# Moving the low-half weight subtraction of the first stages from VectorE to GpSimd, with PSUM copies and small loads reordered

## The diff under test

The `wlo` of units 1, 2, 4 and of 5 to 11 is written by GpSimd instead of VectorE; VectorE keeps units 0 and 3. GpSimd does units 5 to 11 after its wait for the stores of the memory keys and values (`mkv_out`) and the two memsets behind it. VectorE copies all eight `x` tiles out of PSUM, where ScalarE copied every second one. Four small loads (page table, bias, router weights, router bias) are issued by GpSimd at its start instead of after unit 4. SyncE issues the convolution weights' loads earlier, ahead of the waits for units 0 and 1.

```diff
@@ SyncE
             load_whole(1, a["w_mem_kv"][0], NMEM)
-            e.wait_ge(w_lo, 1)
-            load_whole(0, a["w_mem_kv"][1], 0)
-            e.wait_ge(w_lo, 2)
-            load_whole(1, a["w_mem_kv"][1], NMEM)
             taps = a["conv_w"][0].rearrange("j (f p) -> (j f) p", p=P)
             for i in range(2):
                 e.dma_start(crow[0:93, i, :], taps[93 * i:93 * i + 93, :]).then_inc(cw_in, 16)
+            e.wait_ge(w_lo, 1)
+            load_whole(0, a["w_mem_kv"][1], 0)
             e.wait_ge(u_zero, 1)
             for s in range(PH):
                 e.dma_start(crow_raw[5 - s:5 - s + CW, s * NG * SUB:(s + 1) * NG * SUB], a["conv_w"][0][:, FN * P:])\
                     .then_inc(cw_in, 16)
+            e.wait_ge(w_lo, 2)
+            load_whole(1, a["w_mem_kv"][1], NMEM)
@@ GpSimd
             e.tensor_copy(future[:, :], cst[:, 2, :]).then_inc(const_ready, 1)
+            e.dma_start(ptab[:, :], a["page_table"].rearrange("(o b) g -> o (b g)", o=1)).then_inc(small_in, 16)
+            e.dma_start(bias[:, :, :], row_broadcast(a["sb_bias"], [[0, B], [1, NH]])).then_inc(small_in, 16)
+            e.dma_start(wr[:, :, :], a["w_router"][0].rearrange("(k p) e -> p k e", p=P)).then_inc(small_in, 16)
+            e.dma_start(br[:, :], row_broadcast(a["b_router"], [[1, E]])).then_inc(small_in, 16)
             e.wait_ge(const_ready, 16)
@@ GpSimd
+            for g in (1, 2, 4):
+                e.wait_ge(w_lo, g)
+                lo_of(g)
             e.wait_ge(w_lo, U_IN + 1)
-            e.dma_start(ptab[:, :], a["page_table"].rearrange("(o b) g -> o (b g)", o=1)).then_inc(small_in, 16)
-            e.dma_start(bias[:, :, :], row_broadcast(a["sb_bias"], [[0, B], [1, NH]])).then_inc(small_in, 16)
-            e.dma_start(wr[:, :, :], a["w_router"][0].rearrange("(k p) e -> p k e", p=P)).then_inc(small_in, 16)
-            e.dma_start(br[:, :], row_broadcast(a["b_router"], [[1, E]])).then_inc(small_in, 16)
             e.wait_ge(mkv_out, 64)
             e.memset(ubn[:, :, 0:PAST], 0.0).then_inc(u_zero, 1)
             e.memset(ubp[:, :, :, 0:LEAD], 0.0).then_inc(u_zero, 1)
+            with e.Fori(0, 3) as i:
+                for j in range(2):
+                    lo_of_at(U_IN + j + 1, i, 2)
+            lo_of(U_OUTA)
...
                 if n == WSLOTS + 5:
-                    e.wait_ge(w_lo, U_OUTA + 1)
                     lo_of(U_OUTA + 1)
@@ ScalarE
             mem_high(1)
-            x_tiles(1, 4)
             hi_of(2)
...
-            x_tiles(5, KD)
             e.wait_ge(x_step, X_SS)
@@ VectorE
-                for k in range(k0, k1, 2):
+                for k in range(k0, k1):
                     copy_out(TP_X + k, x[:, k, 0:TP], ps[:, bank(TP_X + k), :])
...
-            weights_low(1)
             mem_tile(0)
             mem_tile(1)
             x_tiles(0, 4)
             mem_low(1)
             mem_tile(2)
-            weights_low(2)
             x_tiles(4, 6)
...
-                if k == 4:
-                    weights_low(U_IN)
-            weights_low(U_IN + 1)
             copy_out(TP_CW, cwT[:, :, :].rearrange("p j f -> p (j f)"), ps[:, bank(TP_CW), 0:CW * FS])
...
-                conv_taps(5)
-                weights_low(U_IN + p + 2)
-                conv_taps(8)
+                conv_taps(13)
             state_columns()
```

More of the change, by code:

```diff
@@ L896, in mem_high @@
                      .then_inc(hm_hi, 1)
-            def x_tiles(k0, k1):
-                for k in range(k0, k1, 2):
-                    f = TP_X + k
-                    e.wait_ge(tp_done, f + 1)
-                    e.activation(x[:, k, 0:TP], ps[:, 6 + f % 2, :], ACT.Copy).then_inc(tp_free[f % 2], 1)
             def norm_high(k):
```

## What the kernel has to compute

```python
def mem_kv_projection(mem, g_mem, w_mem_kv):
    ks, vs = [], []
    for layer in range(DEPTH):                       # 2 layers, mem is 256 x 1024
        kv = rmsnorm(mem, g_mem[layer]) @ w_mem_kv[layer]
        mk, mv = jnp.split(kv, [MEM_WIDTH], axis=-1)
        ...

h = rmsnorm(x, prm['g_pre_mix'][layer])
proj = h @ prm['w_in_a'][a]                          # 1024 -> 768 + 768 + 256
ga, gb, qm = jnp.split(proj, [N_CONV_CH, 2 * N_CONV_CH], axis=-1)
u = ga * jax.nn.sigmoid(gb)
u_ext = jnp.concatenate([conv_prev[a], u], axis=1)
new_conv.append(u_ext[:, -(CONV_WIDTH - 1):])
o_main = conv_module_tail(u_ext, ...)                # depthwise, 31 taps, then layer norm and silu
```

## Where the time went without the edit

| | before |
|---|---|
| median of 3 executions | 1870.9 us |
| lowest, highest | 1870.68, 1872.75 us |
| profiled execution: time | 1870.68 us |
| profiled execution: span | 1868.9 us |
| mean granted TensorE clock | 0.947 |
| PE busy | 1703.2 us (91%) |
| DVE busy | 950.4 us (51%) |
| ACT busy | 732.7 us (39%) |
| POOL busy | 535.0 us (29%) |

### Profiler output for the unedited kernel

One profiled execution on the slowest core, in us unless ns is written; L12 is line 12 of the kernel. 1 busy time (PEld: TensorE's weight loads), 2 busy tenths in 40 slices (PEclk: granted clock), 3 DMA queues, 4 the chain that ended last, 5 costly groups with the idle time before them and its releaser, 6 DMA issues.

```text
span 1868.9 us, 28900 instructions
## 1 busy us (share of the span) xinstructions
PE 1703.2 (91%) x11238; PEld 1537.5 (82%) x11238; DVE 950.4 (51%) x1140; ACT 732.7 (39%) x959; POOL 535.0 (29%) x326
## 2 busy tenths in 40 slices
PE   6899787899999997889899997999999999999991
PEld 5898587899999997889565494889898998989881
DVE  6796535211111004231684516767686675857764
ACT  6354443222222123121454223345454444544543
POOL 1001232355554342231000021343241423315242
PEclk9899888999999998999899998899999999999996
DMA  6533202144445232122534215769779696987934
GB/s 209 111 96 114 68 23 68 46 140 140 140 140 186 85 130 89 46 90 69 199 123 133 78 35 146 239 214 286 201 235 248 198 297 195 260 222 229 259 110 154
DMA packets 345379, 282.65 MB, mean 151 GB/s; under 512 B 9585, under 2 KB 309661, under 8 KB 345175
## 3 DMA queue, kind: packets, MB, share of 16 engines
q1 hardware_dynamic: 325619, 253.45, 46.3%
q10 hardware_dynamic: 16532, 16.57, 2.6%
q0 software_dynamic: 3168, 11.80, 2.1%
HBM read 247.40 MB, written 35.10 MB: 151 GB/s over the span
## 4 chain that ended last, share of the span: by engine, by line
PE 44%; issue 27%; POOL 12%; DVE 11%; ACT 4%; DMA 1%; SPq 1%; POOLq 0%; ACTq 0%; DVEq 0%
PE ps L2172 33%; POOL ea L838 9%; DVE cT L1511 2%; PE ps L2300 2%; POOL ea L840 1%; DVE wlo L1388 1%; PE ps L2134 1%; DVE rstd L1353 1%; PE ps L2124 1%; PE ps L2197 1%; DVE zc L1830 1%; PE ps L2541 1%; PE ps L2310 1%; PE ps L2490 1%; ACT zc L1163 1%
## 5 line engine op out<-in xcount | busy, mean ns | idle before, releaser
L2675 PE MATMUL ps<-ejx,ewh 128*128 128x384 f32 x1408 | 402.5, 360 | 2.7 <-issue 1.9
L2014 DVE TENSOR_TENSOR ewl<-eraw,ewh 128x2048 fp32r<-128x2048 f32 (+1 forms) x144 | 303.9, 2111 | 183.1 <-ACT ewh L1266 182.8
L1266 ACT ACTIVATE ewh<-eraw 128x2048 fp32r<-128x2048 f32 (+1 forms) x144 | 255.3, 1773 | 297.1 <-PE ps L2678 165.3
L2678 PE MATMUL ps<-ejx,ewl 128*128 128x192 f32 x1408 | 353.4, 251 | 0.0
L2172 PE MATMUL ps<-hh,whi 128*128 128x260 f32 x1504 | 317.2, 293 | 39.0 <-DVE hl L1744 27.5
L2172 PE MATMUL ps<-hh,wlo 128*128 128x260 f32 x1504 | 309.7, 288 | 0.0
L2172 PE MATMUL ps<-hl,whi 128*128 128x260 f32 x1504 | 309.6, 288 | 0.0
L838 POOL TENSOR_TENSOR ea<-eat,ea 128x128 fp32r<-128x128 f32 x88 | 181.7, 2065 | 424.4 <-ACT ea L1301 424.4
L2172 PEld LDWEIGHTS ps<-hh,whi 128*128 128x128 f32 x1504 | 241.6, 195 | 43.1 <-issue 30.0
L2678 PEld LDWEIGHTS ps<-ejx,ewl 128*128 128x128 f32 x1408 | 269.8, 192 | 0.0
L2675 PEld LDWEIGHTS ps<-ejx,ewh 128*128 128x128 f32 x1408 | 264.4, 188 | 6.3 <-issue 6.3
(11 more groups left out here) (393 smaller groups left out, 2619.3 us busy)
## 6 DMA issues: line engine op xcount, KB each, us to landing
eraw<-in_w_gate_e SPq DMA_DIRECT2D x88, 512.0 KB, 4.6
eraw<-in_w_up_e SPq DMA_DIRECT2D x88, 512.0 KB, 5.9
eraw<-in_w_down_e SPq DMA_DIRECT2D x64, 512.0 KB, 5.8
eraw<-in_w_down_e SPq DMA_DIRECT2D x48, 256.0 KB, 2.7
xs<-zero ACTq DMA_DIRECT2D x10, 1152.0 KB, 4.8
raw<-in_w_gate_d SPq DMA_DIRECT2D x22, 512.0 KB, 3.9
raw<-in_w_up_d SPq DMA_DIRECT2D x22, 512.0 KB, 5.1
raw<-in_w_down_d SPq DMA_DIRECT2D x16, 512.0 KB, 4.3
```

The lines of the kernel that those rows point to most:

```text
L1266: e.activation(ewh[:, s, 0:n], eraw[:, u % RAW, 0:n], ACT.Copy).then_inc(ew_hi, 1)
L2014: e.tensor_tensor(ewl[:, s, 0:n], eraw[:, u % RAW, 0:n], ewh[:, s, 0:n].bitcast(F32), ALU.subtract)\
L2675: e.matmul(ps[:, q, 0:2 * C], ewh[:, s, o:o + P], ejx[:, k, :, :].rearrange("p h n -> p (h n)"), start=(k == 0), stop=(k == KD - 1), skip_ ...
L2678: ins = e.matmul(ps[:, q, C:2 * C], ewl[:, s, o:o + P], ejx[:, k, 0, :], start=False, stop=(k == KD - 1), skip_group_check=True)
```

## On the chip

The kernel now needs 0.81% more time.

The changed kernel took 1884.37 us (median of 6, 1881.84 to 1891.44), the kernel before 1870.76 us on the same chip: a ratio of 1.0081, 95% interval [1.0065, 1.0096]. It is slower by about 0.8%, some 15 us by the ratio. The profiled execution of the changed kernel has a span of 1876.9 us at a clock of 0.945, so it shows 8.0 us of the loss against the span before; what it shows lies within the first 175 us.

A forecast was written before the change was run, and what follows sets the result against it. VectorE was taken as the engine TensorE waits for, at two stalls; gains of about 4, about 4 and 2.5 us (10.5), less 1 for contention and 2 for small loads, net 7.5: 1863.4 us, range 1857.5 to 1868.5.

The forecast's parts named there:

- 10.5 us of gain: At TensorE's two stalls for VectorE: about 4 us at the first, about 4 at the second, 2.5 of clock.
- 3 us of cost: Set against the gain: 1 us for VectorE slower beside GpSimd, 2 us for the small loads at the start.
- The contention term: VectorE slower beside GpSimd, from four shares in 3.01 us against 1.53 and 1.14 elsewhere: 1 us taken.
- The gain of 4 us at the first stall: TensorE's 8.19 us idle before the transposes at 64.53: two subtractions leave the path, 4.5 us less 0.4.
- The gain of 4 us at the second stall: TensorE's 4.65 us idle before 142.53, behind VectorE's tap backlog and one subtraction: about 4 us, VectorE no longer behind.
- 2.5 us of clock: After the second stall, 5 us at granted clock 0.50 cost 2.5 us; regained, as the stall left is under 1.
- The small loads: Run beside the first token and weight loads; before, they kept DMA 0.94 busy for 9 us; 2 us taken.
- The weight unit 5: Waits for the stores (74.07 before, some 4 us earlier after), and is done just as TensorE comes to it.
- The path of the loss to the other side: Small loads push first loads back by all 9 us, contention takes 3.5: 1873 us; chance of slower 0.04.

## Looking back

### Why the prediction was wrong

**The forecast and the cause of the outcome.** The forecast was 1863.4 us, 7.5 us faster, from 10.5 us of gain less 3 us of cost. The changed kernel took 1884.37 us against 1870.76, a ratio of 1.0081 [1.0065, 1.0096]. The main cause is that GpSimd's subtractions stop VectorE, which ate the gain and more. A VectorE instruction that reads two tensors from SBUF, or copies or scales one from SBUF to SBUF, stood still until the GpSimd instruction that was running had ended: a tap took 5.1 us instead of 0.75, a copy of 40 columns 3.88 instead of 0.20. Moving one subtraction saves VectorE 2.28 us and costs it about 4 us. With the subtractions on GpSimd and all loads in their old places the kernel was still slower than before, by 0.51% [0.31, 0.70]. Seven such subtractions added to the kernel before, with results that nobody uses and all else as it was, made it slower by 1.19% [0.91, 1.47], while fills of GpSimd, which read no SBUF, made no measurable difference (1.0003 [0.9987, 1.0019]). The second cause is the four small loads: moved to the start alone, they made the kernel before slower by 0.36% [0.23, 0.49], and with the convolution weights' loads moved as well it was again 0.36%. The whole change over the loads, 1.0081 / 1.0036, leaves about 0.45%, 8 us, for the move of the subtractions and the copies, where 10.5 us of gain less 1 us had been forecast; it is an estimate, as the parts need not add up cleanly.

The Trainium skill says on the page "SBUF — State Buffer", section "Who interferes with whom", that a VectorE instruction with two SBUF inputs contends with a GpSimd instruction that reads SBUF and not with one that only writes, and that the second to start waits for the first to finish. The runs agree on which instructions contend: taps of up to 5.1 us beside subtractions, and a median of 0.746 and no tap over 1.1 us beside fills. On the length of the wait they agree for VectorE; one of GpSimd's added subtractions, begun at 123.65 us, let the rest of eight taps in a row pass, not one, and took 8.43 us.

**The contention term: this step failed.** It had been set at 1 us for the whole change, from four scalings on VectorE that took 3.01 us beside a GpSimd instruction and 1.53 or 1.14 elsewhere. That row held the answer and was read as a mild slowing. GpSimd's instruction beside it, in the kernel before:

```profile
166.84 2.19 POOL L763 TENSOR_TENSOR wring<-wcol,id 128x1152 f32<-128x1152 f32 x1 [92.03 <-PE ps L2300]
```

It ended at 169.03, and the four scalings, begun at 166.17, at 169.18. The four of 1.53 us weren't free of GpSimd either: they began at 179.26, 0.6 us before the end of another such instruction (177.73 to 179.85). So 3.01 us is the cost of one single block by a GpSimd instruction of 2.19 us, and it should have been multiplied: by the length of the subtraction, twice as long, and by the ten subtractions. From 83 to 145 us, 50 taps took 51.8 us, which at 748 ns would be 37.4; with 3.7 us for one copy beside it, 18 us in this stretch alone, for five subtractions. The earlier ones added 8.4 us to the memory low halves (11.62 for 3.25) and 4.3 us to a normalised tile (5.06 for 0.75).

**The gain of 4 us at the first stall: not there.** The argument was that two subtractions leave the path ahead of the convolution weights' transposes. They did. But with the loads back in their places and the subtractions on GpSimd, the transposes came at 65.50 us instead of 64.53, because the low halves of the memory activations of the second layer took 6.71 us instead of 3.25 and one low tile 5.13 instead of 1.1, both under subtractions on GpSimd.

**The gain of 4 us at the second stall, and 2.5 us of clock: half right, and given back ahead of it.** VectorE did take the state columns at once: the stall of 4.65 us shrank to 1.04. But two new stalls, 3.47 us before 104.51 and 4.27 us before 145.13, stand within the units themselves, where TensorE waits for a PSUM bank that VectorE has not read yet. They come to 7.7 us against 3.6 saved, and the clock fell behind both, as it had fallen behind the old one: the granted clock was 0.52 from 104.5 to 108 us and 0.57 from 145 to 148 us, after TensorE had stood idle, against 0.50 from 143 to 148 us before. By these figures that is about 3 us lost instead of 2.5, an estimate. From the convolution weights' transposes to VectorE's first maximum of the attention it was 97.95 us before (64.53 to 162.48) and 102.23 us after (69.51 to 171.74).

**The small loads: right in kind, too small.** 2 us were taken; 1.0036 [1.0023, 1.0049] is 6.7 us. By the kernel's access patterns the two largest are made of pieces of 48 and 32 bytes, 1024 of each, and between 10 and 15 us the DMA engines were busy throughout at 23 GB/s, where 381 GB/s had flowed. The row of before, 0.94 busy for 9 us at 6 GB/s, gave the size of the transfer time, and it should have been laid in front of the weights that were in flight: unit 1's high half came 9.6 us later, and 8.6 us later with the small loads alone moved. The Trainium skill says under "DMA: Bandwidth & Descriptors", section "Issuing engines are not separate DMA queues", that loads of all issuing engines run on the same 16 DMA engines and interleave; the trace agrees, as a load issued by SyncE was held up by ones issued by GpSimd, by these 8.6 us.

**What held.** The weight unit 5, the first that GpSimd does behind the stores, was ready at 83.2 us in the changed kernel, and TensorE came to it at about 83.8, as forecast. That was in part luck: the stores had been taken to land some 4 us earlier than the 74.07 us of before, and landed at 78.38, 4.3 us later; TensorE was late by 5.0 us itself. With the loads back it did not hold: the stores landed at 80.22, with the small loads in flight until about 74 us, and TensorE stood for 4.9 us. That the small loads held the stores up is argued from these times. The path of the loss to the other side had been named in the prediction, both its parts, but priced at 3.5 us of contention and given a chance of 0.04 to be slower.

**What stays open.** The profiled execution of the changed kernel shows 8.0 us of the loss and the timed ones 13.6; the profiled one was among the fastest. How the 0.45% splits between blocks on VectorE and the copies moved from ScalarE was not tried. Nor was the move of the subtractions tried with the loads in their old places and unit 5 in time.

### What to carry to other kernels

Before work is moved from VectorE to GpSimd, look in the trace for a VectorE instruction that ran beside a GpSimd instruction that reads SBUF: if one of them is longer by what was left of the GpSimd instruction, the two engines take turns, and a GpSimd instruction costs a full VectorE nearly its whole length (about 4 us for one of 4.6 here). Such a move pays only where VectorE is idle or does work that isn't held up; here an element-wise product with one input in PSUM took its usual 0.69 us under a subtraction. Cutting the subtraction into eight pieces left the sum of the waits nearly as it was: 12.6 us for 13 taps instead of 13.1, against 9.7 unhindered. Loads made of hundreds of pieces of a few dozen bytes belong where no large load is awaited: moved to the start, four of them put the awaited weights back by 8.6 us and cost the kernel 6.7.

### What the runs showed of the hardware that was not expected

- The wait goes both ways. A GpSimd subtraction of 4.6 us took 8.43 us beside VectorE's taps, which ran on unslowed, and only got through when the row of taps had ended. Cut into eight pieces of 0.74 us, it took 8.3 us.
- A copy of only 40 columns from SBUF to SBUF is held up by GpSimd's fills as well (0.61 to 1.48 us for 0.20), where taps of 512 columns with two SBUF inputs stay at a median of 0.746 us. Under a fill the taps behind the copy went on without delay; under a subtraction they waited with it (3.88 us).
